# A hybrid block on one core: router's second half fed before its norm, item 0 gathered in two halves, the expert loop rotated

## What was changed

For the second token tile the router's product is taken of `u = x * norm * (1 + scale)` before the division by the root; the logits are multiplied by the reciprocal root afterwards, and the product of `shift_f` with the router's weights is worked out by matmuls and added. Slot numbers are stored less 4096, so one VectorE instruction falls away. Item 0 is gathered and turned in two column halves, its layer 1 takes the chunks in the order 4 to 7, 0 to 3, and item 1's gather and turn stand inside it. Expert 1's first pair is issued after expert 0's third pair, not last; the wait for the table stands ahead of expert 1's third and fourth pair. Layer 1 of item 1 stands ahead of the loop, which now turns the activation after layer 2. GpSimd's copies are in two instructions. The last pair of w2 comes in two transfers, for which TensorE waits itself.

```diff
+            def shift_logits():
+                pe.wait_ge(S["rows_in"], 16 * ROW_LOADS)
+                open_bank(pe, "shiftT")
+                for k in range(KD):
+                    mm = pe.matmul(bank_of("shiftT")[:, 2 * k:2 * k + 2], shift_f_b[0:32, P * k:P * k + P], ident[0:32, 0:2],
+                                   start=True, stop=True)
+                ended(mm, "shiftT")
+                turn_h2("h2T10", 1, range(4))
+                wait_evac(pe, "shiftT")
+                open_bank(pe, "shift")
+                for k in range(KD):
+                    for q in range(4):
+                        mm = pe.matmul(bank_of("shift")[32 * q:32 * q + 32, 0:E], shift_bc[:, k, :], wr_sb[:, k, :],
+                                       start=k == 0, stop=k == KD - 1)
+                ended(mm, "shift")
...
             mix(1, 1, range(6, KD))
-            keep_warm("lg1", 16)
-            turn_h2(1)
-            route(1)
+            pe.wait_ge(S["u1_ready"], 1)
+            shift_logits()
+            open_bank(pe, "lgT1")
+            wait_evac(pe, "h2T10")
+            narrow("lgT1", P, wr_sb, hT[:, :, P:2 * P], range(2))
+            keep_warm("lg1", 2)
+            pe.wait_ge(S["u1_ready"], 2)
+            turn_h2("h2T11", 1, (4, 5))
+            turn_h2("h2T12", 1, (6, 7))
+            wait_evac(pe, "h2T11")
+            wait_evac(pe, "h2T12")
+            narrow("lgT1", P, wr_sb, hT[:, :, P:2 * P], range(2, 4))
             turn_logits(1)
...
-            layer1(0, tables)
+            wait_evac(pe, "gathered0")
+            layer1(0, tables, (4, 5, 6, 7, 0, 1, 2, 3))
...
+                if n == 5:
+                    pe.wait_ge(S["sel_ready"], 2)
+                    gather(bAT).then_inc(S["gathered"], 1)
+                if n == 6:
+                    pe.wait_ge(S["hn_ready"], 1)
+                    turn(bHS, hn_cols).then_inc(S["hsel_turned"], 1)
...
-            with pe.Fori(0, last) as i:
-                pe.wait_ge(S["hsel_ready"], i + 2)
-                pe.wait_ge(S["u_read"], i + 1)
-                layer1(i + 1, lambda k: turn_activation(i) if k == 1 else None)
+            layer1(1, lambda k: None)
+            turn_activation(0)
...
+            with pe.Fori(0, end) as i:
                 pe.wait_ge(S["sel_ready"], i + 3)
                 pe.wait_ge(S["actT_ready"], i + 1)
                 gather(bAT).then_inc(S["gathered"], 1)
-                pe.wait_ge(S["x_added"], i + 2)
-                turn_gates(i, bSG)
-                layer2(i, bY)
+                leave(i)                      # turn_gates(i), layer2(i)
                 pe.wait_ge(S["hn_ready"], i + 2)
                 turn(bHS, hn_cols).then_inc(S["hsel_turned"], 1)
-                pe.wait_ge(S["y_ready"], i + 2)
-                pe.wait_ge(S["sgT_ready"], i + 2)
-                scatter("scattered")
+                turn_activation(i + 1)
+                arrive(i)                     # scatter(i)
+                pe.wait_ge(S["hsel_ready"], i + 3)
+                pe.wait_ge(S["u_read"], i + 2)
+                layer1(i + 2, lambda k: None)
...
@@ sync engine
+                if c == 4:
+                    load_pair(1, 0, landing[0], w_landed[0])
-            load_pair(1, 0, landing[0], w_landed[0])
             sp.wait_ge(S["h2_ready"], 2 * TT)
             load_pair(1, 2, landing[1], w_landed[1])
+            wait_evac(sp, "table")
+            n_runs = sp.value_load(run_count, min_val=E, max_val=ITEMS - 1)
             for c in range(LANDING, KD, 2):
                 sp.wait_ge(w_used[c // 2], 1)
                 load_pair(1, c, weights(c, 2), w_loaded[c // 2])
-            wait_evac(sp, "table")
...
+            for part in range(2):
+                s = slice(2048 * part, 2048 * part + 2048)
+                sp.dma_start(weights(10, 2)[:, s], rows[:, s]).then_inc(tail_loaded[part], 16)
...
@@ VectorE
+            wait_full(v, "shift")
+            evacuated(v.tensor_tensor(shift_logit, bank_of("shift")[:, 0:E], br_b, ALU.add), "shift")
+            ffn_root(1)
+            wait_full(v, "h2T12")
+            evacuated(v.tensor_copy(hT[:, 6:8, P:2 * P], ...), "h2T12")
+            wait_full(v, "h2T11")
             ffn_norm(1)
...
-            v.tensor_scalar(posf, posf, 4096.0, None, ALU.add).then_inc(S["pos_ready"], 1)
+            v.sem_inc(S["pos_ready"], 1)
...
@@ ScalarE
-            take_logits(0)
-            half_sums(x_sb, lambda t, s: squares, 1, "x1_ready", "sqrt_x1")
-            take_h2T(1, 1)
+            half_sums(x_sb, lambda t, s: squares, 1, "x1_ready", "sqrt_x1", take_shift)
+            take_h2T(1, 1, 2)
...
+                    for part in range(2):
+                        s = slice(2048 * part, 2048 * part + 2048)
+                        ins = g.tensor_copy(weights(2 * n, 2)[:, s], ring_pairs[:, ds(src, 1), s].rearrange("p a n -> p (a n)"))
+                    ins.then_inc(w_ready[n], 1)
```

## The computation

```python
x = x + gate_m * (merged @ w_out[l])
h = rms_norm(x, norm_ffn[l]) * (1.0 + scale_f) + shift_f
x = x + gate_f * moe_ffn(h, ...)
return rms_norm(x, norm_final)

def moe_ffn(h, w_router, b_router, w1, b1, w2, b2):
    logits = hf @ w_router + b_router
    top_val, top_idx = lax.top_k(logits, TOP_K)
    gate = jax.nn.softmax(top_val, axis=-1)
    ...            # tokens sorted by expert, in blocks
    def expert_block(args):
        xblk, e = args
        u = xblk @ w1[e] + b1[e]
        return swiglu_clamped(u) @ w2[e] + b2[e]
    ...            # rows weighted by gate and added back
```

## Baseline

| what | value |
|---|---|
| median of 3 runs | 1266.53 us |
| profiled execution, its own time | 1266.11 us |
| its span | 1264.3 us |
| PE (TensorE matmul) busy | 1200.9 us, 95% |
| DVE (VectorE) / ACT (ScalarE) / POOL (GpSimd) busy | 554.6 / 171.1 / 286.9 us |
| moved | 465.29 MB, mean 368 GB/s |
| chain that ended last | PE 62%, DMA 26%, DVE 4%, POOL 3% |

### Profiler output for the unedited kernel

The page is one execution under the profiler, slowest core; times in us unless marked ns, Lnnn a source line. Parts: engine busy times, 40 slices in busy tenths (PEclk is TensorE's granted clock), DMA queues, the critical chain, the costliest instruction groups (busy, mean ns, idle before and its releaser), DMA issues.

```text
span 1264.3 us, 16286 instructions
## 1 busy us (share of the span) xinstructions
PE 1200.9 (95%) x5783; PEld 553.4 (44%) x5783; DVE 554.6 (44%) x916; ACT 171.1 (14%) x314; POOL 286.9 (23%) x99
## 2 busy tenths in 40 slices
PE   5999999998999999999999999989999999999996
PEld 2888889855333333333333333333333333333332
DVE  0574775345645424252454344343424345434233
ACT  1212521112111000010011001100000011010002
POOL 0001631000422222222242222222222412222220
PEclk9999999999999999999999999999999999999999
DMA  9944557798799999999998999999998899999994
GB/s 347 314 140 133 211 223 256 224 298 333 316 424 430 429 427 430 428 428 429 385 422 355 429 427 430 428 428 430 428 428 363 361 430 429 429 428 429 429 428 191
DMA packets 63688, 465.29 MB, mean 368 GB/s; under 512 B 7505, under 2 KB 32178, under 8 KB 36018
## 3 DMA queue, kind: packets, MB, share of 16 engines
q1 hardware_dynamic: 58448, 460.24, 88.6%
q10 hardware_dynamic: 5090, 4.49, 1.7%
q0 software_dynamic: 128, 0.26, 0.1%
HBM read 462.09 MB, written 1.05 MB: 366 GB/s over the span
## 4 chain that ended last, share of the span: by engine, by line
PE 62%; DMA 26%; DVE 4%; POOL 3%; issue 1%; SPq 1%; ACT 1%; POOLq 0%; DVEq 0%; ACTq 0%
DMA ring<-in_w 24%; PE bank L872 24%; PE bank L551 11%; PE bank L956 10%; POOL ring L1850 3%; PE bank L573 3%; PE bank L930 3%; PE bank L839 3%; PE bank L741 2%; PE bank L772 2%; DMA ring<-in_w_ada 1%; PE bank L846 1%; DVE gatesT L1470 1%; DVE gatesT L1457 1%; DVE gatesT L1465 1%
## 5 line engine op out<-in xcount | busy, mean ns | idle before, releaser
L872 PE MATMUL bank<-ring,gatesT 128*64 128x512 f32 x2176 | 489.1, 602 | 26.0 <-POOL ring L1850 24.2
L1850 POOL COPY ring<-ring 128x4096 f32 x66 | 240.0, 3639 | 774.9 <-DMA ring<-in_w 623.7
L872 PEld LDWEIGHTS bank<-ring,gatesT 128*64 128x64 f32 x2176 | 155.2, 138 | 328.4 <-issue 320.2
L956 PE MATMUL bank<-ring,gatesT 128*64 128x512 f32 x1088 | 241.2, 595 | 2.2 <-POOLq L1838 2.2
L1453 DVE TENSOR_TENSOR ybT<-bank,modreg 128x512 f32<-128x512 f32 x68 | 43.8, 686 | 355.1 <-PE bank L872 355.0
L551 PE MATMUL bank<-hT,ring 128*128 128x256 f32 x640 | 140.9, 380 | 0.0
L956 PEld LDWEIGHTS bank<-ring,gatesT 128*64 128x64 f32 x1088 | 75.1, 137 | 144.0 <-issue 135.6
L551 PEld LDWEIGHTS bank<-hT,ring 128*128 128x128 f32 x640 | 120.4, 190 | 17.0 <-issue 1.3
L1445 DVE TENSOR_TENSOR x_sb<-x_sb,bank 128x512 f32<-128x512 f32 x136 | 84.2, 679 | 35.1 <-PE bank L930 34.7
L1470 DVE TENSOR_TENSOR gatesT<-bank,modreg 128x512 f32<-128x512 f32 x34 | 23.5, 690 | 156.1 <-PE bank L956 156.1
L930 PE MATMUL bank<-gatesT 64*128 64x512 f32 x280 | 69.6, 615 | 6.4 <-DVE gatesT L1470 2.9
(11 more groups left out here) (297 smaller groups left out, 751.2 us busy)
## 6 DMA issues: line engine op xcount, KB each, us to landing
ring<-in_w SPq DMA_DIRECT2D x192, 2048.0 KB, 19.3
ring<-in_w_ada SPq DMA_DIRECT2D x24, 1024.0 KB, 8.9
ring<-in_w_in SPq DMA_DIRECT2D x20, 1024.0 KB, 5.2
ring<-in_w_out SPq DMA_DIRECT2D x4, 1024.0 KB, 12.0
ring<-in_w_branch_gdn SPq DMA_DIRECT2D x4, 512.0 KB, 5.8
ring<-in_w_branch_lru SPq DMA_DIRECT2D x4, 512.0 KB, 6.8
ring<-modreg ACTq DMA_DIRECT2D x24, 64.0 KB, 6.4
x_sb<-in_x SPq DMA_DIRECT2D x2, 512.0 KB, 5.6
```

The source lines that it names most:

```text
L872: mm = pe.matmul(bank[bU[half]][64 * group:64 * group + 64, :], hsel[:, k % 4, C64 * (k // 4):C64 * (k // 4) + C64], w[:, at:at + 512], st ...
L956: mm = pe.matmul(bank[b][64 * group:64 * group + 64, :], actT[:, k % 4, 64 * (k // 4):64 * (k // 4) + 64], w[:, kk, 512 * group:512 * grou ...
L1850: g.tensor_copy(weights(2 * n, 2), ring_pairs[:, ds(src, 1), :].rearrange("p a n -> p (a n)"))\
```

## Expected

The prediction took the expert stage to be bound by weight transfers at 425 to 430 GB/s and by TensorE following item by item. Front 2.5, loop 1 and end 1.9 us sum to 5.4 us: 1261 us, range 1256 to 1264.5.

## On the chip

The kernel needs nearly the same time, 0.46% less.

The changed kernel takes 1260.3 us (median of 7 runs, 1259.42 to 1263.76) against 1266.8 us for the kernel before in the same series; the ratio is 0.9954, 95% interval 0.9942 to 0.9965. The profiled execution has a span of 1257.9 us, 6.4 us under the one of before.

The account below looks back on a forecast made before the run.

Parts of the forecast that it names:

- the sum: Whole kernel: 2.5 us at the front, 1 in the loop and 1.9 at the end, together 5.4 us.
- the expert stage alternates between transfers and TensorE: Expert stage: weights stream at 425 to 430 GB/s where not held up, and TensorE follows item by item.
- the loop is worth 1 us: TensorE's loop: neighbouring groups of transposes and copies in halves that hold VectorE for less, 1 us in all.
- some seven items: Expert loop: the seven or so items where TensorE sets the time, over which the loop's 1 us was taken.
- the start is worth 2.5 us: Start of the expert stage: gather, slot numbers, bias and slack in the transfers give 2.5 us, which should reach the end.
- the first hole of the transfers: Transfers at 280 to 290 us, share 0.35: expert 1's first pair fills it, about 4.9 us of transfer at 430 GB/s.
- The cap by TensorE: Start: next buffers come free only with layers 1 and 2 of items 1 and 0, which caps the transfers' gain.
- The router was counted as zero: Reordered router: saves its norm, 1.41 us, but adds some 60 small matmuls, a narrow pass and a later square sum.
- the split of the last transfer is worth 1.9 us: End: half of the 16 matmuls run before the last landing and GpSimd's hop falls away, 1.9 us.
- TensorE might wait for the activation: Loop, slower side: turning before the scatter costs 0.4 us in each of 10 items; chance of a slower kernel 0.04.

## Review

### Why the sum was right and its parts were not

The main cause of the gain is the place of one turn in TensorE's loop. With the turn of the activation (four transposes) moved out of the middle of layer 1 and put beside four others after layer 2, an item takes TensorE 26.07 us instead of 26.60. The rotated loop alone, put into the kernel before, took 1263.58 us against 1267.21; the changed kernel with that one turn put back took 1263.93 us against 1260.3 (2.2 us by the ratios to the kernel before) and had the period of 26.60 us again. So about 3.6 of the 6.5 us between the medians are this.

**That the expert stage alternates between transfers and TensorE, and that a gain only counts where the bound one gains: right.** Over 34 items 0.53 us each would be 18 us; 3.6 us arrive. Transfers run at 427 to 431 GB/s while they aren't held up, an expert's 12.6 MB take 29.4 us at that rate, more than TensorE's 26.07, and in such a stretch layer 1 starts every 29.36 to 29.37 us. What TensorE gains on an expert of one item turns into a longer wait for weights; it is kept only in the items that run before transfers hold TensorE up again. In the kernel before with the rotated loop alone, layer 2 starts 0.9 us earlier in the first such stretch, 2.3 us in the second and 4.3 us in the third. How each stretch passes on what it does is argued from these shifts, not tried by itself. The Trainium skill, in "Perfetto Trace Analysis", section Roofline, gives about 435 GB/s for the 16 DMA engines of one core; the trace agrees with its 427 to 431.

**That the loop is worth 1 us, from neighbouring groups of transposes and shorter copies: the step that failed in size, 3.6 us.** The count of some seven items holds (3.6 us are 6.8 times 0.53 us), though they are the items that keep the gain and not all those where TensorE sets the time: in the changed kernel 16 of its items start layer 2 26.06 or 26.07 us after the last. What failed is the saving per item: 1 us over seven items is 0.14 us, and the trace has 0.53. The prediction counted nothing for the pause in layer 1. That pause is 0.68 us in the timeline and layer 1 to gather shortens by 0.83 us; the added turn costs 0.58, of which 0.28 had been idle already in the wait for the item's result y, which VectorE takes out before the scatter. The shorter copies, the other half of the argument, are worth nothing that can be measured: with whole copies the kernel took 1260.46 us at a period of 26.06.

**That the start is worth 2.5 us and that this reaches the end: too high, 0.4 to 1.6 us.** The start itself came as forecast: layer 1 of item 1 begins 2.2 us earlier, and layer 2 of item 0 2.0 us earlier than in the kernel before with only the rotated loop and the split last transfer added. But between those two kernels only 1.0 us is left in the first stretch that waits for transfers, 0.8 us in the later ones, 0.4 us at the last scatter and 1.2 us in the medians, with overlapping intervals. With the activation's turn back in layer 1 the changed kernel lies 1.2 to 1.6 us ahead of the kernel before in those stretches. Filling the first hole of the transfers, 4.9 us of work, gives nothing that can be measured: with the order of transfers of before put back the kernel took 1259.23 us, and the idle time mostly changed places. The cap by TensorE was in the prediction; how little gets through it was not. The router was counted as zero and gained 0.6 us (logits at 299.27 against 299.87 us): the 16 small matmuls that turn `shift_f` ran from 292.58 us beside VectorE's residual sum, and the 64 of its product with the router's weights took 0.76 us together. But that gain isn't safe. In one of the five traced executions with this router (that of the changed kernel with one last transfer) the granted clock fell to 0.50 in it, and the logits came at 300.58 us, 0.7 us later than before. The changed kernel has 2 instead of 16 matmuls there that only keep TensorE busy; whether that brings the fall was not tried. Which of router, gather in halves and order of the chunks brings the 2.0 us was not tried.

**That the split of the last transfer is worth 1.9 us: right as far as the traces go, not settled by the times.** From the last landing to the end of the last item's layer 2 it is 2.0 us in the changed kernel's trace instead of 3.8 before. With the rotated loop the split brings 2.0 us (1261.54 against 1263.58 us); taken out of the changed kernel it costs 1.0 us (1261.33 against 1260.3). Both pairs of intervals overlap. In the traces of both pairs the end is 3.1 us shorter with the split, and part of that is another mechanism than the one foreseen. With the faster loop and one last transfer TensorE idles 2.3 to 2.5 us before its last 16 matmuls, its granted clock falls to 0.50 soon after they begin, and they take 5.35 us; before the change it idled 1.1 us, and they took 3.65. Whether the clock falls in every execution wasn't seen, and falls in only some of them would fit medians that differ by less than 3.1 us.

**That TensorE might wait for the activation, now needed before the scatter: did not happen.** The period is 26.06 to 26.07 us in nearly every item where TensorE sets the time, while the kernel before had one of 27.5 us.

So the sum of 5.4 us against 6.5 measured is close by luck in part. It rests on two errors that offset each other: the start 0.9 to 2.1 us too high, the loop 2.6 us too low.

### What to carry to other kernels

Where transposes stand between long runs of matmuls, put them beside other transposes or where TensorE already waits for another engine, and measure the pause by start-to-start times. Where two resources take turns in setting the time, count a gain per item only over the items that keep it, fewer than those in which that resource leads; filling a hole in the transfers was worth nothing here, where a later transfer must wait for a buffer that another engine holds. Split the last transfer so that the work after its landing is short.

### What the runs showed of the hardware

At the end of two kernels TensorE waited 2.3 and 2.5 us, and the granted clock fell from 1.00 to 0.50, that is from 2.4 to 1.2 GHz, after the work had begun again: in 2 us windows 1.00, 0.90, 0.50. Waits of 1.1 us or less at the end, in the kernel before and with the split transfer, left it at 1.00. The fall doesn't follow each such wait. In the expert loop of the kernel before there are seven waits of 2.2 to 2.3 us for weights; after four of them the 16 matmuls took 5.35 us, after three 3.65:

```profile
912.00 3.65 PE L872 MATMUL bank<-ring,gatesT 128*64 128x512 f32 x16 [2.27 <-POOL ring L1850]
...
941.38 5.35 PE L872 MATMUL bank<-ring,gatesT 128*64 128x512 f32 x16 [2.27 <-POOL ring L1850]
```

In the changed kernel's loop there are eleven waits of 1.95 to 1.97 us, and after five of them layer 1's 64 matmuls took 15.65 us instead of 13.95:

```profile
519.48 3.65 PE L920 MATMUL bank<-ring,gatesT 128*64 128x512 f32 x16 [1.96 <-POOL ring L1956]
...
548.84 15.65 PE L920 MATMUL bank<-ring,gatesT 128*64 128x512 f32 x64 [1.95 <-POOL ring L1956]
...
578.20 3.65 PE L920 MATMUL bank<-ring,gatesT 128*64 128x512 f32 x16 [1.53 <-POOL ring L1956]
```

There the slow clock costs nothing, since TensorE waits for weights anyway: from 519.48 to 548.84 and on to 578.20 us it is 29.36 us both times, and only the wait gets shorter. At the end nothing takes it up, and the wait for the last data costs more than its length: 1.7 us more for 16 matmuls. The Trainium skill, in "TensorE: Matmul & The Clock Gate", Part 1, says that the throttled state is the default and that activity releases it, with 1.2 and 2.4 GHz as the two levels. The trace agrees: the clock is 0.50 or 1.00, and in the kernel with one last transfer it rose again while TensorE worked through the 16 matmuls of 5.35 us (0.50, then 0.74 in the window to 1252 us, then 1.00).
